# Four key tiles and their inputs placed ahead of the input norm, with stacked dt weights

### What is the reference?

```python
u = rmsnorm(x, norm_mix)                       # x: 512 x 1024 (prompt), 8 x 1024 (samples)
z, xBC, dt_raw, pool_in, gate_a, gate_b = split(u @ w_in)
...                                            # SSD branch from xBC and dt_raw, pooling branch, gated merge
x = x + merged @ w_o
mk = mem_prompt @ w_xk                         # mem_prompt: 256 x 1024, does not depend on x
mv = mem_prompt @ w_xv
x = x + cross_attn(rmsnorm(x, norm_x), mk, mv, w_xq, w_xo)
x = x + square(relu(rmsnorm(x, norm_mlp) @ w_up)) @ w_down
```

### Which lines change?

The kernel loads the prompt's memory and two units of w_xk first, then x, then the projection's weights. The four key tiles become the first four tiles of the weight sequence. They run between the turning of x and the norm's broadcast, are copied to an on-chip buffer, stored to DRAM, and loaded back before the attention stage. The small vectors are loaded by GpSimd's queue. The normed x gets eight buffers in place of two, GpSimd makes four of its eight low parts, and the norm's broadcast goes to another PSUM bank. The high and low dt weights stand side by side in one stationary tile of 64 columns: four matmuls per row block in place of six, with the two halves added later (this adds the product of the two low parts). In the middle the query tiles follow the output projection directly, and the norm's sums stand in the middle of the first query tile.

```diff
-T_XBC = 0
+T_KA = 0
+T_XBC = T_KA + 4
...
-T_K = T_O + 8
-T_Q = T_K + 4
+T_Q = T_O + 8
...
+U_LO_POOL = (1, 3, 5, 7)
+U_U = KT - len(U_LO_POOL)
+U_X = U_U + 16 - len(A_LO_POOL) - len(Y_LO_POOL)
...
+        mem_tok0 = at("mem_tok0", [P, 2, D], R_2 + SZ)
+        kT0 = at("kT0", [P, 4, MEM], R_2 + SZ + 8192)
+        mem_hi0 = at("mem_hi0", [P, KT, MEM], R_1 + SZ, R32)
+        mem_lo0 = at("mem_lo0", [P, KT, MEM], R_1 + SZ + 8192, R32)
+        u_all = at("u_all", [P, KT, TT], R_4)
...
+            for m in range(2):
+                sp.dma_start(mem_tok0[:, m, :], a["mem_prompt"][0, m * P:(m + 1) * P, :]).then_inc(mem0_in, 16)
+            for u in range(2):
+                load_unit(sp, T_KA // 2 + u, unit_src("w_xk", u))
             for c in range(NCH):
                 sp.dma_start(x_tok[:, c, :], a["x_prompt"][0, c * P:(c + 1) * P, :]).then_inc(x_in[c], 16)
...
             for u in range(4):
-                load_unit(sp, u, win[:, :, OFF_XBC + u * UW:OFF_XBC + (u + 1) * UW])
+                load_unit(sp, T_XBC // 2 + u, win[:, :, OFF_XBC + u * UW:OFF_XBC + (u + 1) * UW])
...
-            order = [("w_o", u) for u in range(4)] + [("w_xk", 0), ("w_xk", 1)] + [("w_xq", u) for u in range(4)]
+            order = [("w_o", u) for u in range(4)] + [("w_xq", u) for u in range(4)]
...
+            for n, name in enumerate(("norm_mix", "norm_x", "norm_mlp", "norm_final", "pool_scale")):
+                src = a[name] if name == "norm_final" else a[name][0]
+                pool.dma_start(vr1[8 * n:8 * n + 8, :], src.rearrange("(k p) -> k p", p=P)).then_inc(vec_in, 16)
+            pool.dma_start(vr1[40:56, :], a["ssd_norm"][0].rearrange("(k p) -> k p", p=P)).then_inc(vec_in, 16)
+            pool.dma_start(vr2[0:96, :], a["conv_w"][0].rearrange("w (k p) -> (w k) p", p=P)).then_inc(vec_in, 16)
+            pool.dma_start(vr2[96:120, :], a["conv_b"][0].rearrange("(k p) -> k p", p=P)).then_inc(vec_in, 16)
+
+            def split_lo_pool(t):
+                pool.wait_ge(hi_ready, t + 1)
+                pool.wait_ge(lo_ready, t)
+                nc.gpsimd.tensor_tensor(w_lo[:, t % 2], w_raw[:, t // 2 % 2, :, t % 2 * P:t % 2 * P + P],
+                                        w_hi[:, t % 2].bitcast(F32), ALU.subtract).then_inc(lo_ready, 1)
+
+            split_lo_pool(T_KA + 1)
+            split_lo_pool(T_KA + 3)
             pool.wait_ge(xtr_evac, 6)
             pool.wait_ge(xtr_evac_a, 4)
             pool.dma_start(x_dram, x0[:].rearrange("p k n -> p (k n)")).then_inc(spilled, 16)
 
+            for k in U_LO_POOL:
+                pool.wait_ge(uh_ready, k + 1)
+                nc.gpsimd.tensor_tensor(a_lo[:, k, :], u_all[:, k, :], a_hi[:, k, :].bitcast(F32), ALU.subtract).then_inc(pool_lo_p, 1)
...
+            pool.wait_ge(gemm_done, T_O)
+            pool.wait_ge(kt_spilled, 16)
+            pool.dma_start(kT[:, 0:4, :].rearrange("p k m -> p (k m)"), kt_dram).then_inc(kt_back, 16)
...
+            for n in range(4):
+                act.wait_ge(mem_tr, n + 1)
+                nc.scalar.activation(mem_hi0[:, 2 * n:2 * n + 2, :], aux[:, 2 + n % 2, :].rearrange("p (k m) -> p k m", k=2),
+                                     ACT.Copy).then_inc(mem_hi_s, 1)
+            split_hi(act, T_KA)
+            split_hi(act, T_KA + 1)
+
+            def first_keys(t):
+                act.wait_ge(gemm_done, t + 1)
+                nc.scalar.activation(kT0[:, t, :], slot[t % 2][:, 0, 0:MEM], ACT.Copy).then_inc(evacuated[t % 2], 1)
+                split_hi(act, t + 2)
+
             act.wait_ge(x_in[0], 16)
             nc.scalar.activation(x_junk[0][:], x_tok[:, 0, :], ACT.Square, accum_out=tok_sum[:, 0:1])
             turned_x(1)
             act.wait_ge(x_in[2], 16)
             chain(nc.scalar.activation(x_junk[2][:], x_tok[:, 2, :], ACT.Square, accum_out=tok_sum[:, 2:3]))
             turned_x(3)
+            first_keys(0)
             act.wait_ge(tok_v, 3)
             nc.scalar.activation(tok_std[:], tok_sum[:], ACT.Sqrt, bias=eps_col[:, 0:1], scale=1.0 / D).then_inc(tok_a, 1)
             turned_x(5)
             turned_x(7)
-            split_hi(act, 0)
+            first_keys(1)
             act.wait_ge(small_in, 80)
-            nc.scalar.activation(dtw_hi[:], dtw[:], ACT.Copy).then_inc(dtw_hi_s, 1)
+            nc.scalar.activation(dtw_two[:, :, 0:HEADS], dtw[:], ACT.Copy).then_inc(dtw_parts, 1)
             for k in range(KT):
                 act.wait_ge(ut_ready, k + 1)
-                nc.scalar.activation(a_hi[:, k, :], ut[k % 2][:], ACT.Copy).then_inc(uh_ready, 1)
-                if k == 3:
-                    split_hi(act, 1)
+                nc.scalar.activation(a_hi[:, k, :], u_all[:, k, :], ACT.Copy).then_inc(uh_ready, 1)
+                if k == 1:
+                    first_keys(2)
+                if k == 4:
+                    first_keys(3)
+            for k in range(2):
+                act.wait_ge(evacuated[k], uses(T_XBC) + 1)
+            act.dma_start(kt_dram, kT0[:].rearrange("p k m -> p (k m)")).then_inc(kt_spilled, 16)
...
-            for k in range(4):
-                mem_tile(T_K + k, kT, k)
...
+            nc.vector.memset(hcol[HEADS:2 * HEADS, :], 0.0)
             dve.wait_ge(xtr_done, 1)
             nc.vector.tensor_copy(x0[:, :, SEQ:TT], slot[0][:, 0, 0:64].rearrange("p (k b) -> p k b", k=KT)).then_inc(xtr_evac, 1)
+            for n in range(4):
+                dve.wait_ge(mem_hi_s, n + 1)
+                nc.vector.tensor_tensor(mem_lo0[:, 2 * n:2 * n + 2, :], aux[:, 2 + n % 2, :].rearrange("p (k m) -> p k m", k=2),
+                                        mem_hi0[:, 2 * n:2 * n + 2, :].bitcast(F32), ALU.subtract).then_inc(mem_lo_s, 1)
+            split_lo(dve, T_KA)
             turned_x(0)
             row_squares(1)
             turned_x(2)
+            dve.wait_ge(lo_ready, T_KA + 2)
+            split_lo(dve, T_KA + 2)
             row_squares(3)
             turned_x(4)
             dve.wait_ge(tok_a, 1)
             nc.vector.tensor_scalar(cols[:, C_CW:176], g_ps[:, C_CW:176], 0.5, None, ALU.mult).then_inc(xtr_evac, 1)
             dve.wait_ge(xtr_evac, 6)
             dve.wait_ge(xtr_evac_a, 4)
-            split_lo(dve, 0)
             dve.wait_ge(xtr_done, 11)
 
             def u_lo(k):
+                if k in U_LO_POOL:
+                    return
                 dve.wait_ge(uh_ready, k + 1)
-                nc.vector.tensor_tensor(a_lo[:, k, :], ut[k % 2][:], a_hi[:, k, :].bitcast(F32), ALU.subtract).then_inc(u_ready, 1)
+                nc.vector.tensor_tensor(a_lo[:, k, :], u_all[:, k, :], a_hi[:, k, :].bitcast(F32), ALU.subtract).then_inc(u_ready, 1)
 
             for k in range(KT):
-                if k >= 2:
-                    u_lo(k - 2)
-                    dve.wait_ge(u_ready, k - 1)
-                nc.vector.scalar_tensor_tensor(out=halves(ut[k % 2][:]), in0=halves(x0[:, k, :]), scalar=cols[:, CN_MIX + k:CN_MIX + k + 1],
-                                               in1=in_slot(1), op0=ALU.mult, op1=ALU.mult).then_inc(ut_ready, 1)
+                nc.vector.scalar_tensor_tensor(out=halves(u_all[:, k, :]), in0=halves(x0[:, k, :]), scalar=cols[:, CN_MIX + k:CN_MIX + k + 1],
+                                               in1=aux[:, 0:2, 0:HALF], op0=ALU.mult, op1=ALU.mult).then_inc(ut_ready, 1)
                 if k == 1:
-                    dve.wait_ge(dtw_hi_s, 1)
-                    nc.vector.tensor_tensor(dtw_lo[:], dtw[:], dtw_hi[:].bitcast(F32), ALU.subtract).then_inc(dtw_lo_s, 1)
-            u_lo(6)
-            u_lo(7)
-            split_lo(dve, 1)
+                    dve.wait_ge(dtw_parts, 1)
+                    nc.vector.tensor_tensor(dtw_two[:, :, HEADS:2 * HEADS], dtw[:], dtw_two[:, :, 0:HEADS].bitcast(F32),
+                                            ALU.subtract).then_inc(dtw_parts, 1)
+                if k >= 1:
+                    u_lo(k - 1)
+                if k == 4:
+                    dve.wait_ge(lo_ready, T_KA + 4)
+                    split_lo(dve, T_XBC)
+            split_lo(dve, T_XBC + 1)
...
-            for n in range(2 * NCH):
+
+            def turn_x_in(n):
                 if n % 2 == 0:
                     pe.wait_ge(x_in[n // 2], 16)
+                if n in (2, 3):
+                    pe.wait_ge(mem_lo_s, n + 1)
                 if n >= 4:
                     pe.wait_ge((xtr_evac, xtr_evac_a)[n % 2], n // 2 - (n % 2))
                 for j in range(4):
                     k = n % 2 * 4 + j
                     last = nc.tensor.transpose(aux[:, n % 4, j * P:(j + 1) * P], x_tok[:, n // 2, k * P:(k + 1) * P], ident[:])
                 last.then_inc(xtr_done, 1)
+
+            def keep_clock(n):
+
+                for k in range(n):
+                    nc.tensor.transpose(slot[1][:, 1, 3 * P:4 * P], ident[:], ident[:])
+
+            def key_tile(t):
+
+                pe.wait_ge(lo_ready, t + 1)
+                pe.wait_ge(evacuated[t % 2], uses(t) + 1)
+                for kk in range(KT):
```

(158 more changed lines are left out.)

15 lines of the change are left out of this document (4 added, 11 removed).

### What does the profiler show before the change?

The page is one execution under the profiler, slowest core; times in us unless marked ns, Lnnn a source line. Parts: engine busy times, 40 slices in busy tenths (PEclk is TensorE's granted clock), DMA queues, the critical chain, the costliest instruction groups (busy, mean ns, idle before and its releaser), DMA issues.

```text
span 1243.3 us, 22366 instructions
## 1 busy us (share of the span) xinstructions
PE 1208.6 (97%) x9214; PEld 1136.9 (91%) x9214; DVE 744.8 (60%) x1266; ACT 510.1 (41%) x900; POOL 205.1 (16%) x206
## 2 busy tenths in 40 slices
PE   7999999999999999899999999999999999999995
PEld 6999999999889999899999998599999999999995
DVE  6777885577889878834445265435644644544534
ACT  5444445444555687422243235434422422322422
POOL 1000007454112475400010045011000000000000
PEclk9999999999999999899999999999999999999998
DMA  6423234333334867242327258513323322332321
GB/s 220 143 68 101 69 93 145 106 102 111 119 119 143 247 197 213 86 149 91 125 88 262 84 212 315 204 43 111 102 72 99 102 91 79 101 101 71 99 69 69
DMA packets 146091, 156.09 MB, mean 126 GB/s; under 512 B 6866, under 2 KB 135170, under 8 KB 145697
## 3 DMA queue, kind: packets, MB, share of 16 engines
q1 hardware_dynamic: 119124, 126.98, 31.5%
q10 hardware_dynamic: 24976, 17.22, 4.8%
q0 software_dynamic: 1904, 10.65, 2.3%
HBM read 138.74 MB, written 16.75 MB: 125 GB/s over the span
## 4 chain that ended last, share of the span: by engine, by line
PE 91%; DVE 5%; issue 1%; ACT 1%; DMA 1%; SPq 0%; POOL 0%; DVEq 0%; ACTq 0%
PE slot L420 45%; PE slot L438 10%; PE slot L440 5%; PE slot L439 5%; PE slot L437 5%; PE slot L441 5%; PE slot L2028 3%; PE aux L1823 2%; PE aux L2088 1%; PE aux L1815 1%; PE aux L1814 1%; PE slot L1964 1%; PE slot L2136 1%; DMA w_raw<-in_w_in 1%; PE aux L1889 1%
## 5 line engine op out<-in xcount | busy, mean ns | idle before, releaser
L398 ACT ACTIVATE w_hi<-w_raw 128x1024 fp32r<-128x1024 f32 x186 | 196.9, 1059 | 488.8 <-PE slot L420 228.7
L405 DVE TENSOR_TENSOR w_lo<-w_raw,w_hi 128x1024 fp32r<-128x1024 f32 x159 | 197.5, 1242 | 285.7 <-ACT w_hi L398 283.2
L420 PE MATMUL slot<-a_hi,w_hi 128*128 128x260 f32 x1392 | 292.9, 292 | 0.0
L420 PE MATMUL slot<-a_hi,w_lo 128*128 128x260 f32 x1392 | 280.1, 283 | 0.0
L420 PE MATMUL slot<-a_lo,w_hi 128*128 128x260 f32 x1392 | 279.4, 282 | 0.0
L420 PEld LDWEIGHTS slot<-a_hi,w_hi 128*128 128x128 f32 x1392 | 215.2, 189 | 9.9 <-issue 9.6
L420 PEld LDWEIGHTS slot<-a_lo,w_hi 128*128 128x128 f32 x1392 | 214.3, 188 | 0.0
L420 PEld LDWEIGHTS slot<-a_hi,w_lo 128*128 128x128 f32 x1392 | 214.1, 188 | 0.0
L438 PE MATMUL slot<-c_two,w_hi 128*128 128x512 f32 x256 | 100.9, 394 | 0.0
L438 PE MATMUL slot<-b_two,w_hi 128*128 128x512 f32 x256 | 100.9, 394 | 0.0
L610 POOL TENSOR_TENSOR w_lo<-w_raw,w_hi 128x1024 fp32r<-128x1024 f32 x27 | 64.8, 2402 | 144.6 <-ACT w_hi L398 144.6
(11 more groups left out here) (390 smaller groups left out, 2262.7 us busy)
## 6 DMA issues: line engine op xcount, KB each, us to landing
w_raw<-in_w_in SPq DMA_DIRECT2D x32, 1024.0 KB, 5.8
w_raw<-in_w_up SPq DMA_DIRECT2D x16, 1024.0 KB, 5.4
w_raw<-in_w_down SPq DMA_DIRECT2D x16, 1024.0 KB, 5.1
sring<-in_state_ssm SPq DMA_DIRECT2D x16, 512.0 KB, 5.5
out_ssm_sample<-sring ACTq DMA_DIRECT2D x16, 512.0 KB, 4.8
w_raw<-in_w_ssd_proj SPq DMA_DIRECT2D x8, 1024.0 KB, 5.1
cache<-in_cache_mem_k SPq DMA_DIRECT2D x8, 1024.0 KB, 8.8
cache<-in_cache_mem_v SPq DMA_DIRECT2D x8, 1024.0 KB, 7.1
```

Of the source, the lines that this page charges most:

```text
L398: nc.scalar.activation(w_hi[:, t % 2], w_raw[:, t // 2 % 2, :, t % 2 * P:t % 2 * P + P], ACT.Copy).then_inc(hi_ready, 1)
L405: nc.vector.tensor_tensor(w_lo[:, t % 2], w_raw[:, t // 2 % 2, :, t % 2 * P:t % 2 * P + P], w_hi[:, t % 2].bitcast(F32), ALU.subtract).the ...
L420: last = nc.tensor.matmul(slot[t % 2][:, h, 0:HALF], w[:, t % 2, k, :], act[:, k, h * HALF:(h + 1) * HALF], start=(start and k == 0 and n ...
```

### What were the times without the change?

| | before |
|---|---|
| median of 3 runs | 1245.23 us (1245.16 to 1245.98) |
| span of the profiled execution | 1243.3 us |
| TensorE matmuls busy | 1208.6 us, 97% of the span |
| VectorE busy | 744.8 us, 60% |
| ScalarE busy | 510.1 us, 41% |
| GpSimd busy | 205.1 us, 16% |
| mean DMA rate over the span | 126 GB/s |

### What was expected?

TensorE, busy 97% of the span, was taken as the bound. Terms: -11.9 us (middle) + 0.5 (late query load) + 8.6 (opening), about -2.8 us, so 1242.4 us, range 1237.0 to 1246.5.

### What happened to the run time?

Run time stayed within half a per cent, up by 0.46%.

The kernel became slower: 1251.16 us median (1250.41 to 1251.60, 4 runs) against 1245.61 us in the same comparison, a ratio of 1.0046 with a 95% interval of 1.0034 to 1.0058. The profiled execution after has a span of 1249.8 us, 6.5 us more than before.

A forecast was written before the change was run, and what follows sets the result against it.

The forecast's parts named there:

- the middle: Between output projection and query tiles: removing the four key tiles takes out about 11.9 us, the norm sums' 2.04 us stay.
- 0.5 us for a late query load: In the middle: the second query unit queues behind the first two cache loads, released when the output projection ends; 0.5 us charged.
- the opening's term: Kernel start: early loads and key work make the second projection tile start about 8.5 to 9 us later; 8.6 in the sum.
- The late x: Opening's load queue: 3 MB ahead of x, over 9 us of transfer; last x block lands at about 16.5 instead of 8.5.
- The first projection tile at 30: Opening on TensorE: after the third key tile, broadcast, norm products and split, this tile starts at about 30 instead of 19.16.
- The route to a loss that I had named: Opening: key-weight splits on VectorE and ScalarE delay row sums and norm products; first projection near 36, 1248.5 us; slower 0.11.
- my central case: Whole kernel: most of the middle's gain is paid back by x arriving later, 1242.4 us; faster by over 0.2% 0.52.
- The dt products: First projection tile's pass: four products per step in place of six give about 2 us back over eight steps.

### Why was the prediction wrong?

I had forecast 1242.4 us: 11.9 us out of the middle, 0.5 us for a late query load, and about 8.6 us more in the opening. Measured were 1251.16 us. The step that failed is the opening's term. The second tile of the combined projection, the first tile after the pass that also makes the dt products, starts 18.8 us later (50.16 against 31.33) and not 8.6. Along the chain the miss of some 10 us has three parts. The first block of x comes 11.2 us later (in use at 15.91 against 4.72), where I had x 8 us late. From there to the first projection tile it takes 8.3 us more (22.7 against 14.4), where my start at 30 left 2.8 us for the key work. The pass of that tile is 0.65 us shorter (11.52 against 12.17), where I took off 2 us.

**The main cause.** The early key work and its loads lengthen the opening by more than they save later: 18.8 us, while the middle gave 11.9 us. The larger part is the order of the loads. With only the 3 MB of memory and key weights put ahead of x in the kernel before, and no key tile run early, the second projection tile starts at 42.86, 11.5 us late, and the kernel takes 1252.89 us against 1245.35. In that run the chain goes, as before, through the first unit of projection weights, behind x on the same queue, which landed at 24.21 instead of 14.29; after the change it goes through x itself. Both stand behind the same 3 MB. The other 7.3 us (50.16 - 42.86) are the net cost of the key work on the engines and of the rest of the change. The key products are about half of that: with 92 of 96 removed, the tile came 2.8 us earlier, or 3.9 us counted from the first block of x, which came 1.1 us later in that execution. That the remainder is the key weights' splits and the half clock is read from the chains and was not isolated, nor was what else the change moved to GpSimd. A part of the opening's loss is regained on the way: at the last output tile 17.75 of the 18.8 us are left, and 9.2 of the 11.5 us with the loads alone.

**The middle: right.** I forecast that 11.9 us go with the norm still hidden; from the start of the last output tile to the end of the second query tile the trace shows 31.18 us before and 19.29 after. The 0.5 us charged for the second query unit, queued behind cache loads, did not occur: TensorE waits for nothing there.

**The late x: mechanism right, size wrong.** I took 9 us of transfer for the 3 MB, and then counted part of it as replacing a weight unit's transfer, so that the last block of x would land at 16.5 instead of 8.5. But that weight unit had stood behind x in the queue and never delayed it. The first block of x was awaited until 15.86, 11 us later than before. The last of the four blocks was issued at 8.6 and took at least 9.9 us to land, so it was there at 18.5 at the earliest; before, it was awaited until 9.57. The full transfer should have been charged to x.

**The first projection tile at 30: wrong, it began at 38.64.** I had listed the work ahead of it, three key tiles, five norm products and a split, but gave it too little time; of the 8.6 us by which the tile came later than 30, the late x is only about 3 (11.2 less the 8 forecast). From the start of x's turning to the end of the broadcast took 9.9 us before (4.72 to 14.63) and 15.7 after (15.91 to 31.63), and from there to the pass of the first projection tile 7.0 us (to 38.64) in place of 4.5 (to 19.16, where the pass began with the dt products). With the key products cut these two stretches took 12.0 and 7.0 us: 3.7 us of the 8.3 go with the products, and 4.6 stay with the rest of the key work and of the change. The route to a loss that I had named, splits of key weights holding up row sums and norm products, was at 36 and 1248.5 us nearer the result than my central case, though it did not make x later; I had given a loss a chance of 0.11.

**The dt products: right in kind, the gain lost.** At the full clock a step takes 0.47 to 0.49 us in place of 0.70 to 0.73, as 4 of 6 products should. But from the first projection products of the pass to the last, with seven dt steps between them, it took 10.2 us against 10.0, with the granted clock at 0.59 in 39 to 43, after TensorE had waited 3.4 us for a weight split. The 0.65 us by which the pass is shorter come from the first dt step, which ran ahead of that wait, at 34.63.

**Would another order have paid?** Not those tried. With x loaded, turned and normed first, the broadcast ended at 14.78, but the key tiles followed from 21.07 and the second projection tile started at 52.36. When VectorE also took over GpSimd's six splits it was 48.67 (1249.01 us), and with fillers that held the clock 47.09 (1248.75 us). All are more than 11.9 us behind 31.33. With x first and the clock held, the chain starts at the load of the second key unit, which landed only at 25.41. In the orders tried, the late loads and the chain of the key work are therefore not two costs of which one can be taken away: whichever goes first, the other waits. A plainer count would have warned me. In the first 20 us before, TensorE was busy for 1.27 + 4.53 + 3.63 + 2.15 = 11.6 us, so 8.4 us were idle, 3.7 of them before any data had come, and 2.6 us of the busy time (0.82 + 1.75) were filler transposes that could give way. That leaves 7.3 us; the work placed there is four tiles of 2.88 us and two turnings of the memory of 1.97 us, 15.5 us. Whether a still finer interleaving could bring the opening under its break-even stays open.

### What carries over to other kernels?

Moving independent work into an idle opening pays only if its loads, splits and buffers also fit: count the idle time of the engine after its first data, and charge every byte put ahead of the critical input in full to that input. Measure the loads by themselves, without the work that they feed; here they alone cost 11.5 us in the opening, more than the 8.6 us that the forecast allowed for everything. Handing element-wise work to another engine can hold up the first one, so look at the durations of both in the same stretch.

### What was not expected of the hardware?

VectorE operations with both inputs in SBUF were held while GpSimd worked, up to a whole series: a low part of 0.69 us took 2.46 us beside one GpSimd split and 4.25 us beside four GpSimd low parts in a row (34.10 to 39.18), with x first. They ended at 34.12 and 39.75, each 0.55 to 0.57 us after GpSimd (33.57 and 39.18). The norm product in the same stretch, which reads one of its inputs from PSUM, kept its usual time (two in 1.41 us from 34.05). With GpSimd's share moved to VectorE the low parts took 0.69 to 0.70 us. The Trainium skill says in "SBUF — State Buffer", section "Who interferes with whom", that a VectorE instruction with two SBUF inputs contends with a GpSimd instruction that reads SBUF, and that the ports which the two share are an exclusive lock. The traces here agree, with the 2.46 and 4.25 us; the 4.25 us are a wait for more than one GpSimd instruction, since the VectorE operation was issued at 35.50, during the series.

The granted clock fell to half (1.2 of 2.4 GHz) in the middle of the opening, 0.50 in 16 to 19 after a wait of 2.48 us, and a key tile took 3.51 us in place of 2.87; with x first and GpSimd's splits on VectorE it took 5.47 us at 0.51 in 20 to 25, and with 30 fillers in the waits before it the clock stayed at 1.00 there. The kernel before had waited 2.85 us ahead of its first tile and kept 1.00.
